# Expert weight matrices of 2 MB loaded in one transfer each instead of two halves

## What was changed

Buffers 0 to 8 get one transfer of 2 MB per matrix, at the place of the order where the second half stood (the call for the first half returns at once) and with the wait of the second half. The tenth buffer keeps its two transfers. The source is laid out so that each partition still gets two runs of 8 KB in the same places as before. The counts that the engines wait for on w_loaded follow: one transfer per use and not two, by LOADS_OF and LOAD_USES. TensorE's releases of the halves are not touched. The waits of ScalarE and GpSimd on w_loaded, left out below, get LOAD_USES for USES in the same way.

```diff
--- before.py
+++ after.py
@@ -71,6 +71,8 @@
 FRONT_USES = [PRE // NSLOT if s < NSLOT else 0 for s in range(N_ALL)]
 TURN_OF = [MOE_SLOT[:u].count(s) for u, s in enumerate(MOE_SLOT)]
 USES = [MOE_SLOT.count(s) * 2 + FRONT_USES[s] for s in range(N_ALL)]
+LOADS_OF = [2 if s == N_ALL - 1 else 1 for s in range(N_ALL)]
+LOAD_USES = [MOE_SLOT.count(s) * LOADS_OF[s] + FRONT_USES[s] for s in range(N_ALL)]
 HALVES = [(u + odd, half) for u in range(0, 6 * PAIRS, 2)
           for odd, half in (((0, 0), (1, 0), (0, 1), (1, 1)) if TURN_OF[u] else ((0, 0), (0, 1), (1, 0), (1, 1)))]
 J_UQ, J_UKV, J_GATE, J_BR, J_OUT = 8, 9, 10, 16, 19
@@ -558,17 +560,22 @@
                 def load_expert(u, half):
 
                     s, i, part, n = MOE_SLOT[u], u // 6, u % 6, TURN_OF[u]
+                    whole = LOADS_OF[s] == 1
+                    if whole and half == 0:
+                        return
                     if part < 4:
-                        src = (w_gate if part < 2 else w_up)[bass.ds(l * E + 2 * i + part % 2, 1), 512 * half:512 * half + 512, :]
-                        src = src.rearrange("e (p k) n -> p e (k n)", p=P)
+                        src = (w_gate if part < 2 else w_up)[bass.ds(l * E + 2 * i + part % 2, 1), :, :]
+                        src = src.rearrange("e (h p k) n -> p (e h) (k n)", h=2, p=P)
                     else:
-                        src = w_down[bass.ds(l * E + 2 * i + part % 2, 1), :, :].rearrange("e (p k) n -> p e (k n)", p=P)
-                        src = src[:, :, 2048 * half:2048 * half + 2048]
+                        src = w_down[bass.ds(l * E + 2 * i + part % 2, 1), :, :].rearrange("e (p h k) n -> p (e h) (k n)", h=2, p=P)
                     if s < NSLOT:
                         sp.wait_ge(w_free[s], l * USES[s] + FRONT_USES[s] + (2 * n + half if n else 1))
                     elif n:
                         sp.wait_ge(w_free[s], l * USES[s] + (2 * n - 1 + half))
-                    sp.dma_start(slot_half(s, half, 4 * F), src).then_inc(w_loaded[s], 16)
+                    if whole:
+                        sp.dma_start(slot_mem(s, 2, 4 * F), src).then_inc(w_loaded[s], 16)
+                    else:
+                        sp.dma_start(slot_half(s, half, 4 * F), src[:, half:half + 1, :]).then_inc(w_loaded[s], 16)
 
                 for j in range(NSLOT if l else 0, PRE):
                     load(j, l)
@@ -657,7 +664,7 @@
                 def weights(j, n):
 
                     s = j % NSLOT
-                    pe.wait_ge(w_loaded[s], l * (16 * USES[j % NSLOT]) + 16 * (j // NSLOT + 1))
+                    pe.wait_ge(w_loaded[s], l * (16 * LOAD_USES[j % NSLOT]) + 16 * (j // NSLOT + 1))
                     rows = {J_UQ: 2, J_UKV: 1}.get(j, 4 if J_BR <= j < J_OUT else DK)
                     return W[:, s, 0:rows * n].rearrange("p (k n) -> p k n", n=n)
 
@@ -1160,7 +1167,7 @@
 
                     def weights_e(part, rows, n):
                         s = MOE_SLOT[6 * i + part]
-                        pe.wait_ge(w_loaded[s], l * (16 * USES[s]) + 16 * (FRONT_USES[s] + 2 * TURN_OF[6 * i + part] + 2))
+                        pe.wait_ge(w_loaded[s], l * (16 * LOAD_USES[s]) + 16 * (FRONT_USES[s] + LOADS_OF[s] * (TURN_OF[6 * i + part] + 1)))
                         return [slot_half(s, half, n) for half in range(2)]
 
                     def both(o, part, release):
...
```

More of the change, by code:

```diff
@@ L1334, in make_hi @@
                         if c == 0 or (l, i) == (0, 2):
-                            act.wait_ge(w_loaded[j % NSLOT], l * (16 * USES[j % NSLOT]) + 16 * (j // NSLOT + 1))
+                            act.wait_ge(w_loaded[j % NSLOT], l * (16 * LOAD_USES[j % NSLOT]) + 16 * (j // NSLOT + 1))
                             act.sem_inc(wait_seen, 1)
@@ L2295, in _ @@
                 pool.wait_ge(ev["pad_zero"], since("pad_zero") + 1)
-                pool.wait_ge(w_loaded[J_UQ % NSLOT], l * (16 * USES[J_UQ % NSLOT]) + 16 * (J_UQ // NSLOT + 1))
+                pool.wait_ge(w_loaded[J_UQ % NSLOT], l * (16 * LOAD_USES[J_UQ % NSLOT]) + 16 * (J_UQ // NSLOT + 1))
                 raw = W[:, J_UQ % NSLOT, 0:2 * 768].rearrange("p (a n) -> p a n", n=QH)
@@ L2301, in _ @@
                 pool.wait_ge(ev["uq_made"], since("uq_made") + 1)
-                pool.wait_ge(w_loaded[J_UKV % NSLOT], l * (16 * USES[J_UKV % NSLOT]) + 16 * (J_UKV // NSLOT + 1))
+                pool.wait_ge(w_loaded[J_UKV % NSLOT], l * (16 * LOAD_USES[J_UKV % NSLOT]) + 16 * (J_UKV // NSLOT + 1))
                 raw = W[:, J_UKV % NSLOT, 0:H * P].rearrange("p (a n) -> p a n", n=P)
```

## The program it belongs to

```python
D_MODEL, SEQ, DEPTH, N_EXPERTS, D_EXPERT = 1024, 256, 2, 16, 512
for l in range(DEPTH):
    ...                                   # token mixing, x <- LayerNorm(alpha * x + mixed)
    y = grouped_moe(x, router_w, router_bias, exp_w_gate[l], exp_w_up[l], exp_w_down[l])
    x = layer_norm(DN_ALPHA * x + y, ln2_g[l], ln2_b[l])

def grouped_moe(x, router_w, router_bias, w_gate, w_up, w_down):
    ...                                   # comb: weights of the top 2 experts of the best group
    for e in range(N_EXPERTS):
        h = jax.nn.silu(xt @ w_gate[e]) * (xt @ w_up[e])
        y = y + comb[:, e:e + 1] * (h @ w_down[e])
```

## Where the time went without the edit

| | |
|---|---|
| time, median of 3 runs | 1101.32 us (1099.93 to 1102.14) |
| profiled execution, its own time | 1098.06 us |
| its span | 1096.3 us |
| PE busy | 1068.7 us, 97% |
| PE L1177 (gate, up), share of the chain | 15% |
| DMA q1, share of 16 engines' span | 65.4%, 286.01 MB |
| expert stages, from the slices | GB/s 411 to 427 in slices 14 to 19 and 34 to 39 |

### Profiler output for the unedited kernel

How to read it: one execution, slowest core, us unless ns; L and a number is a source line. 1 busy time by engine, 2 the same in 40 slices (tenths; PEclk the granted TensorE clock), 3 DMA queues, 4 the chain that set the end, 5 groups by cost and what they waited for, 6 DMA issues and landing times.

```text
span 1096.3 us, 18458 instructions
## 1 busy us (share of the span) xinstructions
PE 1068.7 (97%) x7780; PEld 750.1 (68%) x7780; DVE 502.5 (46%) x1017; ACT 403.6 (37%) x751; POOL 10.9 (1%) x16
## 2 busy tenths in 40 slices
PE   7999999999999999999899999999999999999996
PEld 7998899989754434343399979998996534343432
DVE  5775775468563111110268667655684711111103
ACT  5467564547222111111254656545471211111112
POOL 0001000000000000000000010000000000000000
PEclk9999999999999999999999999999999999999998
DMA  8650622327849999999935324422297599999994
GB/s 296 229 184 20 231 79 87 139 84 293 348 157 411 425 427 426 427 426 425 412 109 220 115 84 171 152 78 78 78 359 294 236 408 427 426 426 427 426 427 171
DMA packets 70377, 291.57 MB, mean 266 GB/s; under 512 B 5357, under 2 KB 9749, under 8 KB 45205
## 3 DMA queue, kind: packets, MB, share of 16 engines
q1 hardware_dynamic: 69200, 286.01, 65.4%
q10 hardware_dynamic: 1093, 4.34, 1.0%
HBM read 289.29 MB, written 1.05 MB: 265 GB/s over the span
## 4 chain that ended last, share of the span: by engine, by line
PE 83%; DMA 5%; DVE 5%; SPq 4%; ACT 2%; issue 1%; ACTq 0%; DVEq 0%
PE bank L1177 15%; PE bank L702 10%; PE bank L711 10%; PE bank L715 10%; PE bank L1220 8%; PE bank L1035 5%; DMA fqk<-in_w_down 5%; SPq L571 4%; PE bank L856 3%; PE bank L647 3%; PE bank L1085 2%; PE bank L641 2%; PE bank L884 1%; PE bank L883 1%; PE bank L1141 1%
## 5 line engine op out<-in xcount | busy, mean ns | idle before, releaser
L715 PE MATMUL bank<-xh,W_lo 128*128 128x256 f32 x1000 | 143.4, 282 | 0.0
L715 PEld LDWEIGHTS bank<-xh,W_lo 128*128 128x128 f32 x1000 | 129.7, 190 | 0.1
L2221 DVE SCALAR_TENSOR_TENSOR zs<-bank,slot_w,zs 128x512 f32<-128x512 f32 x16 | 12.0, 751 | 192.0 <-PE bank L1177 192.0
L1761 DVE TENSOR_TENSOR W_lo<-W,hi_front 128x1024 fp32r<-128x1024 f32 x62 | 74.2, 1223 | 43.8 <-ACT hi_front L1340 43.3
L1761 DVE TENSOR_TENSOR W_lo<-W,w_hi 128x1024 fp32r<-128x1024 f32 (+1 forms) x96 | 90.1, 953 | 8.4 <-ACT w_hi L1340 7.7
L702 PE MATMUL bank<-xh,w_hi 128*128 128x256 f32 x568 | 87.5, 290 | 0.0
L1340 ACT ACTIVATE w_hi<-W 128x1024 fp32r<-128x1024 f32 (+1 forms) x96 | 79.5, 838 | 17.5 <-PE bank L711 16.2
L711 PE MATMUL bank<-xl,w_hi 128*128 128x256 f32 x568 | 82.9, 282 | 1.1 <-DVE xl L2034 1.1
L2231 DVE TENSOR_TENSOR oe_lo<-bank,oe_hi 128x512 fp32r<-128x512 f32 x32 | 22.1, 692 | 134.0 <-ACT oe_hi L1658 134.0
L702 PEld LDWEIGHTS bank<-xh,w_hi 128*128 128x128 f32 x568 | 74.3, 189 | 1.2 <-issue 0.3
L711 PEld LDWEIGHTS bank<-xl,w_hi 128*128 128x128 f32 x568 | 73.6, 188 | 1.9 <-DVE xl L2034 1.9
(11 more groups left out here) (343 smaller groups left out, 1881.6 us busy)
## 6 DMA issues: line engine op xcount, KB each, us to landing
W<-in_w_in SPq DMA_DIRECT2D x22, 2048.0 KB, 8.4
gdn_body<-in_w_up SPq DMA_DIRECT2D x24, 1024.0 KB, 18.4
W<-in_w_gate SPq DMA_DIRECT2D x24, 1024.0 KB, 19.0
W<-in_w_down SPq DMA_DIRECT2D x24, 1024.0 KB, 22.2
gdn_body<-in_w_gate SPq DMA_DIRECT2D x20, 1024.0 KB, 22.6
gdn_body<-in_w_down SPq DMA_DIRECT2D x16, 1024.0 KB, 20.7
W<-in_w_branch SPq DMA_DIRECT2D x6, 2048.0 KB, 8.5
W<-in_w_up SPq DMA_DIRECT2D x12, 1024.0 KB, 18.3
```

What stands on the lines that cost most here:

```text
L715: mm = pe.matmul(o, lo[:, k, :], a_hi[:, k, :], start=False, stop=k == w_rows(j) - 1)
L1761: dve.tensor_tensor(lo_half(i), piece_of_w(i), hi_half(i).bitcast(F32), ALU.subtract).then_inc(ev["lo_made"], 1)
```

## A guess before measuring

The prediction took the weight-transfer stream to bound the end of the expert stage; new gaps less closed old ones gave 1101.3 + 0.4 + 0.4 = 1102.1 us, 8 in 10 between 1098.3 and 1105.5 us.

## Measured

Change in run time: +0.41%.

The kernel got slower: 1105.7 us (1103.82 to 1106.55) against 1101.13 us (1099.9 to 1102.76), median of 6 runs each, a ratio of 1.0041 with a 95% interval of [1.0029, 1.0052]. The profiled execution after took 1104.72 us, its span 1102.9 us. The two profiled executions differ by more than the medians, by 6.7 us (1104.72 against 1098.06): the one before was 3 us under its median, the one after 1 us.

The account below looks back on a forecast made before the run.

Parts of the forecast that it names:

- within 0.2%: Whole kernel: time after the change within 0.2% of before, chance 0.55; slower by over 0.2% had 0.27.
- The end hangs on the stream of the weights: Expert stage: what delays the weight stream delays the end one for one; a faster stream gives back only 4.2 us.
- The first refill goes out 3.4 us later, and a backlog hides all later ones: Each layer's first refill: first half waits for the second, 3.4 us later; later in the stage a backlog hides that.
- The new gap: Layer 1, near 884 us: prefetches end at 884.0, refill data follow 1.7 us after issue, leaving about 1.5 us.
- The old gap: Layer 1, about 894 us: the 1.1 us gap closes, as the four refills run until after 895.
- The sum: Whole kernel: net +0.4 us in layer 1 and +0.4 us in layer 0, from 1101.3 to 1102.1 us.
- The rival: Saturated queues: 52 expert transfers per layer, not 96, speed the stream, ending near 1097.1 us; faster by over 0.2%: 0.18.

## Review

### Why the kernel got slower and the forecast of "within 0.2%" was wrong

The main cause: a whole matrix can be refilled only when both of its halves have been read, so its one transfer goes out 3.4 us later than its first half did. At the first refill of each layer nothing else is queued, so the DMA queue runs dry: gaps of 1.7 us in layer 0 and 2.8 us in layer 1 that were not there before. A second gap, of some 1 us per layer before, was expected to close and did not. The stream of weights sets the end of each layer's expert stage, so what it loses comes out at the end, to within about 1 us. With only the first two refills of each layer put back to halves, and all the others whole, the kernel took 1100.06 us against 1099.84 us before (0.9996, [0.9987, 1.0005]); with only those two made whole it took 1103.66 us (1.0039, [1.0025, 1.0053]).

Point by point:

- *The end hangs on the stream of the weights.* Right. The stream lost 4.7 us more than before in the two layers by its windows, and the kernel 4.6 us by its medians. In five other kernels, with refills whole, in halves, late or early, the two agreed within 1.2 us. TensorE's waits for weights in the last pair of experts went from 2.2 and 2.0 us to 4.6 and 4.1 us.
- *The first refill goes out 3.4 us later, and a backlog hides all later ones.* Right in layer 0: the gap between the last prefetch and the refill grew from 5.85 to 9.27 us. In the profiled layer 1 it grew to 10.84 us, as the granted clock was at its lower level, 1.2 GHz, from 878 to 880 us (0.50) and the first matmuls of the gate took 4.08 us where they had taken 2.79. The clock is not the cause: the kernel with only the first two refills whole had mean clocks of 0.994 to 0.995 in its timed runs, and the kernel before beside it 0.993 to 0.997, and it was slower by 0.39%. A stretch at the lower level only widens a gap that is there.
- *The new gap is 1.4 and 1.5 us.* Too small: 1.7 and 2.8 us, for two reasons. The count ran from the end of the backlog to the first data of the refill, as if the stream then stood at full rate at once. The windows show a ramp: 164 GB/s and then 369, before 418 is reached. Where the first refills were late but of 1 MB, the gap in layer 0 was 2.0 us, with 111 and 319 GB/s. The second reason holds for layer 1 alone: the stretch at the lower clock made the refill 1.6 us later still. Over all kernels with late first refills the gap was 1.7 to 2.0 us where the refill went out 9.3 us after the last prefetch, and 2.7 to 3.0 us where it went out 10.8 to 11.0 us after it. So about 1 us of the miss is the chance of such a stretch.
- *The old gap of 1.0 and 1.1 us closes, since the refills then last beyond it.* This is the step that failed most. The forecast moved the end of the refills and left the next transfer, into x_tok, where it was. In layer 0 that transfer had gone out 2.7 us before the refill ahead of it landed; now it went out at 351.50 us, 3.0 us before that landing (354.5), and the dip still came: 332, 303 and 352 GB/s, 1.4 us, and 0.9 us in layer 1. The lead had hardly grown, and a transfer that was out before the queue ran dry was taken as enough. With a transfer of 2 MB moved ahead of it, at 350.43 us and 5.0 us before its predecessor landed, the windows read 459, 377 and 422 GB/s and the kernel took 1102.74 us, 1.0024 [1.0016, 1.0033] of before, against 1.0041 [1.0029, 1.0052] with the change alone.
- *The sum.* Forecast +0.8 us. The new gaps were 1.6 us larger than forecast (4.5 for 2.9) and the old ones changed by +0.2 us where -2.1 was forecast: 0.8 + 1.6 + 2.3 = 4.7 us. The direction came out as the sum had it, but the range of the time was missed, by 0.2 us: 1105.7 us against an upper end of 1105.5 us.
- *The rival: fewer transfers speed up the stream by a per cent or more.* They did not. With 84 of the 88 whole transfers kept and the first refills back in halves, the ratio was 0.9996 [0.9987, 1.0005], so a gain of more than 1.4 us is ruled out, and none is resolved. The full rate over 160 us and more of each layer was 428 GB/s after and 426 GB/s before, about half of a per cent at most, worth some 1 us over both layers.

The Trainium skill bears on this. Its page "SBUF — State Buffer", section "The DMA setup-cost knee", advises to join what one moves into the largest single transfer, because each pays about 2 us that doesn't grow with its bytes. A transfer that starts on an idle queue agrees: the first 1 MB of the kernel before, issued at 322.93 us after a window of 2 us with 0 GB/s, landed after 4.8 us (2.46 us by 426 GB/s, the rest 2.3 us):

```profile
DMA to landing us min/median/max: 4.8/4.8/4.8
```

But behind a backlog that cost is hidden at 1 MB already, where the stream ran at 426 to 427 GB/s. Going to 2 MB gave at most about 1 us by the windows, and the later issue lost 4.6 us.

What stays open: why a transfer that is out 3.0 us before its predecessor lands still leaves a dip. The trace shows single packets of 8 KB at such a place that take 1.1 to 1.9 us where most take 0.31, but not what they wait for.

### What to carry to other kernels

When a queue has a backlog, transfers of 1 MB or of 2 MB make little difference, but the moment at which one can be issued does where the backlog ends: joining two transfers that wait for separate releases moves the first to the time of the second, and one such place without a backlog is enough to make the stream stop. Look for the point where the backlog is thinnest, here the first refill of a ring of buffers, and keep that one fine-grained. Count a gap from the windows' GB/s with its ramp, and don't take a transfer as seamless because it was issued before the queue ran dry. A longer wait of TensorE at one place is no proof of a loss either: add up all its waits, and look for a kernel that has the same wait and not the loss.

### What the runs showed of the hardware that was not expected

A gap in the stream costs more than its empty time, since the rate climbs over some 4 us (164, 369, 418 GB/s). A transfer issued 2.4 to 3.3 us before its predecessor landed left a dip of 0.9 to 1.5 us, one with 1.7 us a dip of 2.3 us, and one with 5.0 or 5.4 us a dip of 0.2 us.

A longer wait of TensorE can cost more than itself. In layer 1 of the kernel after, the wait of 2.8 us for the last up matrices was followed by a stretch at the lower clock level:

```profile
1070.00:1072.00 2.00, 0.10 (x2) 0.10 (x4) 0.00 (x0) 0.00 (x0) 0.00 (x0) 1.00 1.05 438
1072.00:1074.00 2.00, 2.00 (x6) 0.58 (x8) 0.00 (x0) 0.00 (x0) 0.00 (x0) 0.53 0.96 410
```

The last up product, a line of the chain of the kernel after, took 8.78 us:

```profile
1071.90 8.78 PE bank L1184 x30
```

In layer 1 of the kernel with only the first refills in halves and all others whole, a wait of 2.6 us was not followed by one, and the same product took 7.08 us in its chain. In layer 0 of that kernel a wait of 2.8 us was followed by one, and it took 8.78 us:

```profile
524.73 8.78 PE bank L1187 x30
...
1069.42 7.08 PE bank L1187 x30
```

The clock thus took 1.7 us of the product there. In the kernel after, 1.4 us of this reached the end of layer 1, since the later wait for a down matrix (0.3 us before) fell away. It did not follow every wait of this length: layer 0 of the kernel after had a wait of 2.8 us and no such stretch behind it. In the profiled executions it came behind five of eight waits of 2.6 to 3.5 us for these matrices, and behind none of the six of 1.3 or 1.4 us. This, and not the stream, is most of the difference between the 6.7 us by which the two profiled executions differ and the 4.7 us that the dips give.
